# Steps of the middle stage end nine pieces ahead of the hosting pass's end instead of two

**Profiler page.** The page is one execution under the profiler, slowest core; times in us unless marked ns, Lnnn a source line. Parts: engine busy times, 40 slices in busy tenths (PEclk is TensorE's granted clock), DMA queues, the critical chain, the costliest instruction groups (busy, mean ns, idle before and its releaser), DMA issues.

```text
span 2492.5 us, 39253 instructions; the slowest of 8 cores (2460.1 to 2492.5 us)
## 1 busy us (share of the span) xinstructions
PE 2316.4 (93%) x12708; PEld 1124.7 (45%) x12708; DVE 1379.2 (55%) x2381; ACT 805.8 (32%) x1541; POOL 237.7 (10%) x485
## 2 busy tenths in 40 slices
PE   5997999899989999799999999999999989999996
PEld 3553444344434444344444444444444435544442
DVE  2444664466644556346664566645665456656544
ACT  2122441134412344123442144312442125434311
POOL 1111011111111100001000010000000010000100
PEclk9998999999999999899999999999999989999998
DMA  8899557877888798645235443344424453332442
GB/s 145 147 167 227 112 97 127 153 200 169 153 194 157 186 200 128 200 148 195 89 110 171 151 153 113 126 163 149 161 90 158 147 174 102 127 111 98 148 141 88
DMA packets 120052, 366.03 MB, mean 147 GB/s; under 512 B 9584, under 2 KB 10096, under 8 KB 119280
## 3 DMA queue, kind: packets, MB, share of 16 engines
q0 software_dynamic: 40896, 138.82, 29.4%
q1 hardware_dynamic: 78960, 224.70, 27.9%
HBM read 425.22 MB, written 51.38 MB: 191 GB/s over the span
## 4 chain that ended last, share of the span: by engine, by line
PE 73%; DMA 13%; issue 5%; DVE 5%; ACT 3%; POOL 1%; DVEq 0%; SPq 0%; ACTq 0%; POOLq 0%
PE ps L469 40%; PE ps L481 19%; DMA WGU<-wgu 6%; PE ps L504 5%; PE ps L590 3%; DMA WGU<-wgu1b 3%; DMA H<-x 2%; PE ps L492 2%; DMA wd1b<-WD 1%; PE ps L538 1%; ACT JUNK L611 1%; DMA wgu1b<-WGU 1%; DVE H L699 1%; PE ps L526 1%; DVE SC L739 1%
## 5 line engine op out<-in xcount | busy, mean ns | idle before, releaser
L469 PE MATMUL ps<-XNT,WGU 128*128 128x512 bf16 (+2 forms) x5984 | 1296.1, 372 | 48.7 <-DMA WGU<-wgu 29.9
L469 PEld LDWEIGHTS ps<-XNT,WGU 128*128 128x128 bf16 x5984 | 580.1, 99 | 666.5 <-issue 99.5
L481 PE MATMUL ps<-WD,HID 128*128 128x512 bf16 x2816 | 649.3, 381 | 8.8 <-DMA WD<-wd 7.5
L604 ACT ACTIVATE TH<-ps 128x512 f32<-128x512 f32 (+1 forms) x374 | 213.0, 570 | 1037.6 <-PE ps L469 1037.3
L682 DVE SCALAR_TENSOR_TENSOR SG<-TH,ps 128x512 bf16<-128x512 f32 (+1 forms) x374 | 244.5, 654 | 488.6 <-ACT TH L604 487.5
L699 DVE SCALAR_TENSOR_TENSOR H<-ps,H 128x512 f32<-128x512 f32 x512 | 349.4, 689 | 222.6 <-PE ps L481 213.4
L481 PEld LDWEIGHTS ps<-WD,HID 128*128 128x128 bf16 x2816 | 266.7, 98 | 324.3 <-issue 30.1
L687 DVE TENSOR_TENSOR HID<-ps,SG 128x512 bf16<-128x512 f32 (+1 forms) x374 | 246.9, 660 | 179.5 <-PE ps L469 161.1
L649 ACT ACTIVATE P<-SC,NM 128x385 bf16<-128x385 f32 (+1 forms) x256 | 154.2, 605 | 199.1 <-DVE NM L744 198.6
L504 PE MATMUL ps<-WIN,XNTB 128*128 128x288 bf16 (+2 forms) x768 | 154.8, 346 | 17.6 <-DVE XNTB L704 17.6
L822 POOL TENSOR_SCALAR SS<-SS 128x1 f32<-128x1 f32 x128 | 31.0, 242 | 1467.1 <-ACT JUNK L611 1465.3
(11 more groups left out here) (56 smaller groups left out, 999.9 us busy)
## 6 DMA issues: line engine op xcount, KB each, us to landing
WGU<-wgu2b SPq DMA_DIRECT2D x138, 512.0 KB, 3.5
WGU<-wgu1b SPq DMA_DIRECT2D x121, 512.0 KB, 4.0
WGU<-wgu POOLq DMA_DIRECT2D x93, 512.0 KB, 9.8
WD<-wd2b SPq DMA_DIRECT2D x13, 1536.0 KB, 7.6
WD<-wd1b SPq DMA_DIRECT2D x12, 1536.0 KB, 10.7
out<-H POOLq DMA_DIRECT2D x32, 512.0 KB, 4.6
WD<-wd2b SPq DMA_DIRECT2D x12, 1280.0 KB, 6.1
H<-x POOLq DMA_DIRECT2D x27, 512.0 KB, 7.6
```

Source lines behind the costliest of these rows:

```text
L469: i = e.matmul(out=PS[bank(*s)][:, 0:nn], lhsT=w[:, 0 if kind == "gate" else 1, k, :], rhs=XNT[ps % 2][:, k, o:o + nn], start=(k == 0), st ...
L481: i = e.matmul(out=PS[bank(*s)][:], lhsT=HID[:, hid_slot(ps, c), li * 128:(li + 1) * 128], rhs=WD[:, ci, nh * 512:(nh + 1) * 512], start=( ...
L604: e.activation(out=TH[:, k % 2, 0:nn], in_=PS[bank(*s)][:, 0:nn], func=AF.Tanh, scale=0.5).then_inc(tanh_done, 1)
```

**Starting point.**

- time, median of 3 runs: 2486.76 us (2485.53 to 2847.99)
- profiled execution, its own time: 2494.01 us
- span of the slowest core (core 7): 2492.5 us
- TensorE (PE) busy: 2316.4 us, 93%
- VectorE (DVE) busy: 1379.2 us, 55%
- ScalarE (ACT) busy: 805.8 us, 32%
- GpSimd (POOL) busy: 237.7 us, 10%
- mean granted clock of core 7: 0.977

**Task.**

```python
for l in range(DEPTH):                     # DEPTH 1, x is (8, 4096, 1024)
    h = h + 0.5 * swiglu(rms_norm(h, ffn1_norm[l]), ffn1_w_gate[l], ffn1_w_up[l], ffn1_w_down[l])   # D_FF 2816
    u = rms_norm(h, mix_norm[l]) @ w_in[l]
    q, k, v, pc = jnp.split(u, [512, 640, 768], axis=-1)
    q, k = rope(q), rope(k)                # first 16 of 64 dims of 8 and 2 heads
    a = window_attention(q, k, v, sink_logits[l])        # +-128 tokens, softmax with a sink
    p = multiscale_pool(pc, pool_w[l], pool_scale[l])    # windows 2, 4, 8, 16
    h = h + jnp.concatenate([a, p], axis=-1) @ w_out[l]
    h = h + 0.5 * swiglu(rms_norm(h, ffn2_norm[l]), ffn2_w_gate[l], ffn2_w_up[l], ffn2_w_down[l])
return rms_norm(h, final_norm)
```

**Patch.** In a hosting pass the place of the last middle step falls from two pieces ahead of the list's end to nine. All middle steps of the pass are squeezed in proportion; their order among themselves, and the pieces, stay.

```diff
             steps = mid_steps(p, 1 <= p <= 6)
             last = max(x for x, _ in steps)
             first = 0.0 if 1 <= p <= 6 else 4.5
-            scale = (len(fills) - 2.0 - first) / last
+            scale = (len(fills) - 9.0 - first) / last
             places += [(first + x * scale, st) for x, st in steps]
```

**Predicted.** TensorE was taken to bound the stage where the change acts. The terms 17 - 4 - 7 made some 6 us slower: 2493 us, between 2476 and 2512, with chance 0.92 within 2% and 0.05 slower by over 2%.

**After the run.** New time over old: 1.0245, so slower.

| | before | after |
|---|---|---|
| median of the timed runs | 2486.18 us | 2564.69 us |
| fastest run | 2485.53 us | 2541.39 us |
| ratio | 1 | 1.0245, 95% interval 1.0203 to 1.0288 |

The ratio leaves out the runs in which the cores of one half of the chip ran at a lower clock (one before, two after). The median after is the profiled execution. In it the slowest core's last pass, which hosts no middle steps, ran at a granted clock of 0.84 and took 152.23 us, against 129.57 us at 1.00 before. The two other runs behind the ratio stand at 2541.39 and 2544.77 us, so 55 to 59 us (2.2 to 2.4%) are the change's own.

What follows compares the result with a forecast made beforehand.

Steps and rivals of the forecast that it cites:

- Hardly any time is to be had: In 160 us holding a steady hosting pass, TensorE is busy for 158.34 at full clock; its waits total 1.7 us.
- The tail: At each hosting pass's end, down pieces cover less: about 2 us slower in 8 passes, 17 us, replacing 4 of waits.
- estimates of 1.5 and 0.6: At a hosting pass's end: about 1.5 us wait at the last flip, 0.6 us more for turns and attention product.
- Two slips: At the pass's end: 40 matmuls make pieces of eight; only first and last hosting pass waited longer, 1.24 and 1.40 us.
- Of the waits on scores, perhaps 7 us go: Third and fourth tile's scores leave the down pieces, where VectorE is crowded; perhaps 7 of 27 us of waits go.

**Why the prediction was wrong.**

The prediction gave 2493 us, with 2476 to 2512 as its range; the changed kernel takes 2541 to 2565 us.

**The main cause is the new order of the work at the front of five hosting passes, where the prediction did not look.** Squeezing all middle steps by 67/74 let some of them pass feed-forward pieces, and the output norms of the pass before, that they had stood behind. With the front of those passes (first tile's scores, exponentials and softmax scaling, third tile's flip and projection) put back to its old places and all behind it left as changed, the time was 0.9999 of the kernel before (0.9975 to 1.0024), instead of 1.0245 (1.0203 to 1.0288).

The front has two parts, which were also undone one at a time. The table gives the length of a steady hosting pass (passes 7, 9 and 11, all eight cores of one execution each):

| | mean, us | range, us |
|---|---|---|
| kernel before | 175.15 | 175.09 to 175.22 |
| changed kernel | 185.99 | 184.93 to 187.89 |
| scores with their exponentials put back | 183.42 | 182.60 to 184.07 |
| softmax scaling, flip and projection put back | 180.96 | 180.47 to 181.88 |
| both put back | 176.30 | 176.18 to 176.44 |

So the projection's part gives back 5.03 us, the scores' 2.57, the two together 9.69, more than their sum; 1.15 us remain for the tail (the last tile's steps, up to the last flip, the transposition that hands its rows to the next pass). Which engine's order does it was read from the timelines of pass 7, and tested only in part:

- *Scores.* Score evictions came to stand ahead of the last down eviction of an output tile. Before, they filled VectorE while ScalarE and GpSimd worked on that tile's norm; after, VectorE idled 2.47 us for the root, and two score evictions lay 6.93 us apart instead of 4.40. The third score pair also passed a gate product of 1.89 us that had filled TensorE ahead of it. TensorE waited 5.85 us for a bank, where it had waited 1.58. In the kernel before, moving just the first two score steps ahead of one down piece each stretched the interval to 6.39 us and the pass to 179.13, so this swap alone costs 4 us. The third pair then waited only 2.1 us, with the gate product still ahead of it.
- *Projection.* The softmax scaling came to stand ahead of a gate and up pair's evictions, so VectorE idled 1.76 us for the exponentials and did the pair afterwards; the flipped rows came late, and TensorE waited 3.15 us where it had waited 0.21. The projection also stood two pieces behind its flip instead of three. How much is the order and how much the distance was not separated.

The Trainium skill, page TensorE: Matmul & The Clock Gate, section Architectural detail, says that ScalarE and VectorE work their queues strictly in order. The trace agrees: VectorE sat idle 2.47 us for a root while the product of the next score pair, done on TensorE since 1168.1, stood behind the output norm in its list (evicted at 1177.66).

Point by point:

- *"Hardly any time is to be had",* read from 160 us that were called a steady hosting pass: this step failed first. The window (1170 to 1330 us) left out the first 34 us of the pass (1135.90 to 1311.03) and took in 19 us of the next one. Over the pass itself TensorE idled 6.38 of 175.13 us, not 1.7 of 160, and 4.4 of them were waits on scores in the stretch that was left out.
- *The tail, "about 2 us in each of 8 passes":* the mechanism was right. Down pieces cover less, and the last flip waits 1.45 us and the attention product 0.4, against estimates of 1.5 and 0.6. All that was left of it, with the front back, is 1.15 us in a pass. (Two slips did no harm: 40 matmuls in 8.80 us are eight down pieces of five, not five of eight, and a flip in pass 3 had already waited 3.9 us.)
- *"Of the waits on scores, perhaps 7 us go":* this step failed. The waits of 27.0 us grew to 41.8. They were put to the third and fourth tile by where those stand in the list; where the waits lie in a pass was not looked up. In pass 7 they are the first tile's: 2.8 us at the pooling product after its second score pair and 1.58 at its third pair, among the down pieces of the pass before. Just these two the squeeze changed, from 2.8 to 2.1 us and from 1.58 to 5.85.
- *No term for a change of order.* The sum counted how many pieces lie between steps; nothing in it asked which step now precedes which on VectorE, ScalarE and TensorE. It also had no term for the clock: in the three steady passes 4.02, 2.94 and 1.26 us of 11.58, 11.68 and 9.80 are the same 982 matmuls taking longer, in the first of them at a granted clock of 0.96 instead of 1.00.

The kernel before held the warning. Its hosting pass 13 has three tiles and 70 pieces, so its scale was 68/81.75 already, about the changed kernel's 67/81.75. Its waits of TensorE:

```profile
PE ps L526 <- DVE SC L739: 5.7, 1, 5.7
...
PE ps L569 <- DVE SC L739: 2.1, 1, 2.1
```

These are the changed kernel's waits of 5.85 and 2.1 us, to be read before the change was made. In the changed kernel pass 13 is squeezed further, to 61/81.75, and is no longer than before (162.1 to 163.0 us over the eight cores, against 162.2 to 163.9): which steps swap matters, not the squeeze as such.

One theory fell on the way: that ScalarE's exponentials, now ahead of the output norm's squares, hold the squares up. Moved ahead in the kernel before they did cost (pass 181.42 us, 1.0116 in all), but moved back in the changed kernel they gave only 1.46 us of a pass (184.53 us), and the score wait stayed at 5.3. And a tail squeezed harder than the change does it, in all eight hosting passes and with the front kept, made 1.0178: the tail was cheap here, not in general.

**What to carry to other kernels.**

Stretching or squeezing a list of steps that is interleaved with another one changes the order on every engine, the bounding one included, and not only the distances. List, for each in-order engine, which pairs of steps swapped: a step that waits for another engine must not move ahead of one that could run during that wait. Read a steady pass from its first step to its last, not in a window of round numbers. And look for a stretch of the kernel before that already has the new spacing; its waits are a measurement of the change.

**What the runs showed of the hardware.**

Behind both new waits of pass 7 TensorE also worked slowly for a while. Windows of the changed kernel (columns as above), over the 5.85 us wait, behind it, and right behind the 3.15 us wait:

```profile
1172.00:1182.20 10.20, 4.35 (x16) 1.50 (x14) 7.53 (x11) 4.71 (x12) 1.43 (x4) 0.52 0.63 237
1182.20:1195.80 13.60, 10.23 (x55) 4.59 (x53) 9.72 (x21) 6.61 (x16) 4.36 (x9) 0.98 0.72 254
1195.80:1199.20 3.40, 3.14 (x12) 1.65 (x13) 2.48 (x10) 0.00 (x0) 0.00 (x0) 0.58 0.54 219
```

In the first and the last the granted clock is near half, the lower of its two levels (1.2 GHz against 2.4). In the first it stays there after work resumes: the 16 matmuls at 1178.77 took 5.55 us instead of 3.63. Then it is back at 0.98. The Trainium skill, page TensorE: Matmul & The Clock Gate, section What's actually happening, says that the throttled state is the default and activity releases it, which these rows bear out. With both waits gone the steady pass had a granted clock of 1.00 (pass 7; 0.99 in passes 9 and 11, as before).

A low clock does not always cost time. In the kernel before, the gate product behind the pooling product's wait took 1.89 us at a granted clock of 1.00 in pass 7, but 3.01 and 2.97 us at 0.60 and 0.63 in passes 9 and 11. There the third score pair, which stands behind it, waited 0.3 us and not at all, instead of 1.58 us, and the three passes are equally long (175.13, 175.23 and 175.13 us): the slow product filled time that VectorE needed anyway.

That waits on two causes, undone together, give back more than the two undone singly (9.69 against 7.60 us in the mean pass) was not expected, and why was not looked into.
